# Sums of squares in three visits of TensorE, and ScalarE's squares ahead of x's fourth chunk

### What is the reference?

```python
def _rmsnorm(x, g):
    xf = x.astype(jnp.float32)
    y = xf * lax.rsqrt(jnp.mean(xf * xf, axis=-1, keepdims=True) + RMS_EPS)
    return (y * g.astype(jnp.float32)).astype(x.dtype)

def _attention_branch(h, w_in, w_out, cos, sin):
    proj = h @ w_in.astype(h.dtype)
    qkv = proj[..., :3 * N_GROUPS * ATTN_WIDTH].reshape(B, S, 3, N_GROUPS, N_HEADS, HEAD_DIM)
    q = _apply_rope(qkv[:, :, 0], cos, sin)
    k = _apply_rope(qkv[:, :, 1], cos, sin)
    ...

def reference(x, p, positions, ...):
    cos, sin = _rope_tables(positions)
    for i in range(DEPTH):
        h = _rmsnorm(x, pre_norm_g[i])
        ...
```

### Which lines change?

TensorE no longer sums after each chunk. Behind chunk 2 it does the second block's first three steps and then the sums of chunks 0 to 2, behind chunk 5 the sums of 3 to 5, behind chunk 7 those of 6 and 7. ScalarE squares chunks 0 to 2, with the second block's high part between them, before it waits for x's chunk 3; after that each square follows the next chunk's high part.

```diff
+        SUMMED_BEHIND = {2: (0, 1, 2), 5: (3, 4, 5), KC - 1: (6, 7)}
...
                         if k == 2:
-                            sum_squares(0)
-                            second_group(0)
-                            sum_squares(1)
-                            second_group(1)
-                        elif k > 2:
-                            sum_squares(k - 1)
-                    sum_squares(KC - 1)
-                    for k in range(2, KC):
+                            for early in range(3):
+                                second_group(early)
+                        if k in SUMMED_BEHIND:
+                            for chunk in SUMMED_BEHIND[k]:
+                                sum_squares(chunk)
+                    for k in range(3, KC):
                         second_group(k)
...
-                LAG = 2
-                for k in range(KC + LAG):
-                    if k == 3:
-                        w.act_hi(act, 1)
-                    if k < KC:
-                        act.wait_ge(s_x[k], 16)
-                        act.activation(h[0][:, k, :], x[k], ACT.Copy, scale=chan[:, PRE0, k:k + 1]).then_inc(s_hhi, 1)
-                    if k >= LAG:
-                        i = k - LAG
-                        wait(act, s_sum, i - 2)
-                        act.activation(squares[i % 3], x[i], ACT.Square).then_inc(s_sq, 1)
+                def high_part(k):
+                    act.wait_ge(s_x[k], 16)
+                    act.activation(h[0][:, k, :], x[k], ACT.Copy, scale=chan[:, PRE0, k:k + 1]).then_inc(s_hhi, 1)
+
+                def square(k):
+                    wait(act, s_sum, k - 2)
+                    act.activation(squares[k % 3], x[k], ACT.Square).then_inc(s_sq, 1)
+
+                for k in range(3):
+                    high_part(k)
+                square(0)
+                w.act_hi(act, 1)
+                for k in (1, 2):
+                    square(k)
+                for k in range(3, KC):
+                    high_part(k)
+                    if k > 3:
+                        square(k - 1)
+                square(KC - 1)
```

### What did one profiled run look like?

The page is one execution under the profiler, slowest core; times in us unless marked ns, Lnnn a source line. Parts: engine busy times, 40 slices in busy tenths (PEclk is TensorE's granted clock), DMA queues, the critical chain, the costliest instruction groups (busy, mean ns, idle before and its releaser), DMA issues. The chain is left out here.

```text
span 603.1 us, 12585 instructions; the slowest of 8 cores (601.9 to 603.1 us)
## 1 busy us (share of the span) xinstructions
PE 589.4 (98%) x4778; PEld 551.2 (91%) x4778; DVE 383.2 (64%) x967; ACT 267.3 (44%) x686; POOL 202.3 (34%) x227
## 2 busy tenths in 40 slices
PE   7999999999999999999999999999999999999898
PEld 6599899899999989989989989998889999998897
DVE  3758694596397387478469469472655054999634
ACT  5743344325316305414424425328653065698641
POOL 3328326316315335325424433300000011598110
PEclk9999999999999999999999999999999999999999
DMA  8855007106204304403501600625567948776681
GB/s 251 284 175 184 36 0 244 38 0 204 78 1 154 127 1 141 140 1 107 175 1 73 208 2 11 235 74 172 169 204 221 317 174 262 237 220 207 177 279 37
DMA packets 25020, 84.75 MB, mean 141 GB/s; under 512 B 3072, under 2 KB 4864, under 8 KB 24960
## 3 DMA queue, kind: packets, MB, share of 16 engines
q1 hardware_dynamic: 24960, 83.94, 43.1%
HBM read 83.41 MB, written 0.52 MB: 139 GB/s over the span
## 5 line engine op out<-in xcount | busy, mean ns | idle before, releaser
L148 PE MATMUL all_bank_p<-layer_h_hi,all_w_hi 128*128 128x336 f32 (+2 forms) x488 | 167.4, 343 | 1.0 <-DVE layer_h_lo L1134 1.0
L150 PE MATMUL all_bank_p<-layer_h_hi,all_w_lo 128*128 128x336 f32 (+2 forms) x488 | 161.3, 331 | 0.0
L149 PE MATMUL all_bank_p<-layer_h_lo,all_w_hi 128*128 128x336 f32 (+2 forms) x488 | 161.3, 330 | 0.0
L196 POOL TENSOR_TENSOR all_w_lo<-all_w_raw,all_w_hi 128x1024 fp32r<-128x1024 f32 x38 | 90.5, 2383 | 130.7 <-ACT all_w_hi L190 130.7
L148 PEld LDWEIGHTS all_bank_p<-layer_h_hi,all_w_hi 128*128 128x128 f32 x488 | 91.7, 188 | 10.0 <-issue 4.0
L150 PEld LDWEIGHTS all_bank_p<-layer_h_hi,all_w_lo 128*128 128x128 f32 x488 | 91.7, 188 | 5.8
L149 PEld LDWEIGHTS all_bank_p<-layer_h_lo,all_w_hi 128*128 128x128 f32 x488 | 91.8, 188 | 4.8
L837 ACT ACTIVATE at_x_or_values_and_prob<-at_x_or_values_and_prob,at_bias 128x520 f32<-128x520 f32 x32 | 23.4, 732 | 132.7 <-DVE at_bias L1090 132.7
L1025 DVE TENSOR_TENSOR at_rope_parts_or_mixed<-all_bank_p,all_sin 64x160 f32<-64x160 f32 (+3 forms) x120 | 70.2, 585 | 1.6
L1022 DVE TENSOR_TENSOR at_rope_parts_or_mixed<-all_bank_p,all_cos 128x512 f32<-128x512 f32 (+2 forms) x38 | 27.9, 734 | 44.3 <-PE all_bank_p L150 38.7
L527 PE MATMUL all_bank_p<-all_h_queries,all_w_raw 128*128 128x160 f32 x352 | 50.5, 300 | 0.0
(11 more groups left out here) (294 smaller groups left out, 1096.0 us busy)
## 6 DMA issues: line engine op xcount, KB each, us to landing
all_w_raw<-w SPq DMA_DIRECT2D x136, 512.0 KB, 5.6
all_w_raw<-xt SPq DMA_DIRECT2D x8, 512.0 KB, 3.7
at_x_or_values_and_prob<-xk SPq DMA_DIRECT2D x5, 512.0 KB, 9.4
all_h_queries<-xq SPq DMA_DIRECT2D x1, 640.0 KB, 12.2
all_cos<-xk SPq DMA_DIRECT2D x1, 512.0 KB, 13.4
all_sin<-xk SPq DMA_DIRECT2D x1, 512.0 KB, 14.0
at_deep_prob<-xk SPq DMA_DIRECT2D x1, 512.0 KB, 15.2
all_cos<-pw SPq DMA_DIRECT2D x1, 512.0 KB, 6.3
```

The costliest lines, as they stand in the source:

```text
L148: pe.matmul(out, lhs[0], rhs[0], start=first, stop=False)
L149: pe.matmul(out, lhs[0], rhs[1], start=False, stop=False)
L150: return pe.matmul(out, lhs[1], rhs[0], start=False, stop=last)
L196: eng.tensor_tensor(self.lo[n % NW][:], self.raw[SPLIT[n] % NRAW][:], f(self.hi[n % NW][:]), ALU.subtract).then_inc(self.s_lo, 1)
```

### How long did it take before?

| what | value |
|---|---|
| time, median of 3 runs | 605.78 us (605.02 to 606.04) |
| the profiled execution | 604.95 us, span 603.1 us (slowest core) |
| spans of the eight cores | 601.9 to 603.1 us |
| TensorE busy | 589.4 us (98%) |
| VectorE busy | 383.2 us (64%) |
| ScalarE busy | 267.3 us (44%) |
| GpSimd busy | 202.3 us (34%) |

### What was expected?

TensorE was taken to set the pace in the first 36 us and to be 98% busy later; four fewer visits save 1.2 us, about 0.3 us idling is lost, net gain 0.9 us: 604.9 us, range 603.9 to 605.9.

### What happened to the run time?

Run time stayed within half a per cent, down by 0.23%.

The changed kernel took 604.44 us (median), the kernel before 606.08 us in the same comparison: a ratio of 0.9977, 95% interval 0.9966 to 0.9988. That is 1.4 us faster, between 0.7 and 2.1. (The medians are over all executions; only those in which no die was held at a lower granted clock go into the ratio and the 1.4 us.) The profiled execution took 604.24 us, its span is 602.5 us on core 4, the slowest.

The account below looks back on a forecast made before the run.

Parts of the forecast that it names:

- The main cause: TensorE's sums of squares in the head: seven visits become three, each joined sum saves about 0.3 us, together 1.2 us.
- The counter-term: TensorE ahead of the second block: the first sum was partly free there; now TensorE idles about 0.3 us.
- It passes to the end: After the head: TensorE is 98% busy and hardly waits, so time saved should reach the end almost whole.
- the tables "move little": Rope tables on VectorE: ready at 34.2 us and moving little, still ahead of the first keys, done near 35.3 us.
- ScalarE's reordering was counted only as a delay: ScalarE in the head: x's fourth high part slips from 15.35 to about 17 us; fourth square waits for the first sum.
- let TensorE starve at the sixth chunk: Strongest opposing case: delays add up, TensorE starves at the sixth to eighth chunk by 1 to 2 us, kernel 606.6 us.
- within 0.2%: Whole kernel's time against before: within 0.2% given 0.60, faster by over 0.2% 0.34, slower by over 0.2% 0.06.

### Why the prediction held, and what it left out

The forecast was 604.9 us, 0.9 us less than before, with a range of 603.9 to 605.9; the kernel took 604.44. In the head, where the change acts, the measured gain is 0.95 us, from the first key matmul of x's third chunk to the spread of the tables (21.63 to 20.68 us, medians of eight cores).

**The main cause, forecast and shown.** TensorE goes into the sums of squares three times instead of seven; each going in and out is a visit. With all else as changed and the sums taken apart into seven visits again, the same stretch took 22.01 us, 1.33 us more: 0.33 us for each visit (the forecast said 0.3). In the trace a lone sum holds up the key matmuls for 0.76 us, a sum behind another for 0.43 to 0.46. In the rows the price lies at the ends of a visit: 0.09 us more on the way in, and on the way out 0.55 to 0.57 us from the last sum to the next key matmul, which then takes 0.50 us instead of 0.40. The sums use tiles of 32 columns, the key products tiles of 128. The Trainium skill (TensorEngine Tiling (Array Packing), Key Properties) says that "Changing tiling mode (not just tile) drains the TensorE". The trace agrees in that the price comes at each change and not between sums; how much of the 0.33 us is the drain, no run here tells apart. Two things in the trace bear on it. After the change a key matmul behind a plain wait, with no sum ahead, is slow as well (0.47 us for the third chunk's first, on core 4), so part of the price may be that of any pause. And the sums also differ from the keys in element type (float32 against float32r), but the spread, which lays out the tables and is float32 too, on all 128 columns, starts 0.15 us behind the last key matmul, the keys' own distance (35.52 to 35.67 us on core 4): on the way in the type alone adds nothing. For the way out this is not shown.

**The counter-term, forecast and shown.** Before, the first sum ran while TensorE waited for the second block of weights. With the changed kernel's first sum put back there, the stretch took 20.62 us: in that place it costs 0.39 us and not 0.76, so the change gave up 0.37 us (forecast 0.3). Together 4 x 0.33 - 0.37 = 0.95 us. Both terms were sized a little low, and the two misses partly cancel in the sum.

**It passes to the end, forecast and shown.** The tail behind the first spread is 566.8 to 567.0 us on every core of both kernels.

**Off in size: the tables "move little".** Counted from the third chunk's first matmul they are ready at 20.01 us instead of 19.58, 0.43 us later. The cause is ScalarE's wait of 1.00 us for the first sum ahead of squaring x's fourth chunk: the later high parts stand behind it, and VectorE's low parts and angles behind these. With the first sum put back ahead of the second block this wait was gone and the tables were ready at 19.49 us. Their lead over TensorE's spread shrank from 2.05 to 0.66 us, where the forecast had about 1.1 (35.3 less 34.2 us); with the sum put back it was 1.13. It still costs nothing, but the next gain of this kind beyond 0.66 us would wait for the tables.

**The step that missed: ScalarE's reordering was counted only as a delay.** The forecast feared that ScalarE's later high parts would let TensorE starve at the sixth chunk; that wait is real but small (0.16 us, on one of eight cores). What it did not see is that the joined visits need ScalarE's new order. With TensorE's three visits and ScalarE's old order the stretch was 20.66 us on a core whose data was on time, but 21.57 and 21.94 us on the two cores where x's fourth chunk came late, because the third chunk's square stood behind the wait for the fourth and TensorE idled in mid-visit. With one more weight block loaded ahead of the fourth chunk, so that it landed late, the three visits with ScalarE's old order took 21.84 us (median of the cores) and the whole change 20.67. ScalarE's new order with the seven old visits gained nothing (ratio 1.0002, 0.9990 to 1.0013). The kernel's time is that of its slowest core, so late cores count. By the time of the whole kernel alone this is not shown: three visits with ScalarE's old order came to a ratio of 0.9988 (0.9977 to 0.9998), the whole change to 0.9977 (0.9966 to 0.9988), and the two intervals overlap.

**The chances.** The likelier outcome was put at "within 0.2%"; the measured ratio is 0.23% below one, and its interval lies on both sides of that line, so which of the two outcomes came is not settled. Of the 1.4 us timed, 0.95 are shown in the trace. The other 0.45 are not settled: the interval reaches down to 0.7 us, so they may be scatter, and two of the eight cores before had a stretch longer by 0.12 and 0.20 us, with a late fourth chunk.

### What carries over to other kernels?

- When small matmuls of another shape are strewn among the large ones, count the visits and not only the work: read the price from the start of a lone one to the next large matmul, against the distance of two small ones in a row. But first look whether a visit lies in a wait that is there anyway; that one is better left alone. Here the changed kernel with its first sum put back into the old wait had the shortest stretch (20.62 us) and a longer lead of the tables (1.13 instead of 0.66 us).
- Work joined into fewer visits needs its inputs sooner as a set. An engine that prepares them in program order should do so ahead of any wait for data that the set does not need; compare all cores, since those with late data show it most.
- Where landing times scatter from core to core, measure a stretch from an event behind the landing. The difference of 0.95 us in 600 was clear to a few hundredths on most cores that way, while the timed ratio left it between 0.7 and 2.1. Look at the granted clock just ahead of the stretch as well: at 0.50 there, one core's stretch came out 0.46 us shorter.

### Unexpected in the hardware

In the run of the whole change with one more weight block ahead of x's fourth chunk, VectorE's two scalings of the tables took 2.94 us on core 5, where they took 0.76 us before and after, and TensorE waited 1.73 us for them (VectorE, GpSimd, then TensorE):

```profile
33.32 2.94 DVE L1173 TENSOR_TENSOR at_v_turned_in<-at_v_turned_in,at_x_or_values_and_prob 128x256 f32<-128x256 f32 x2
```

```profile
33.62 2.36 POOL L196 TENSOR_TENSOR all_w_lo<-all_w_raw,all_w_hi 128x1024 fp32r<-128x1024 f32 x1 [8.40 <-ACT all_w_hi L190]
```

```profile
36.40 0.89 PE L651 MATMUL all_bank_t<-at_v_turned_in,at_x_or_values_and_prob 128*128 128x256 f32 x3 [1.73 <-DVE at_v_turned_in L1173]
```

The rows point at GpSimd. It began the low part of the third weight block at 33.62 us, 0.30 us behind the start of VectorE's pair, and ended at 35.98; VectorE ended 0.28 us later. On the other 63 cores of the eight traced executions it began 0.50 us or more behind, and there the pair took 0.76 or 0.77 us. So VectorE's second scaling seems to have been held up by GpSimd's operation, which got in between the two. That is argued from one core, and GpSimd's times are rough in this profile; no run moves that operation alone.

The change brought the two operations closer. Before, GpSimd began 0.99 or 1.00 us behind the pair's start on seven of eight cores, after the change 0.50 to 0.53 us on seven of eight (on core 4):

```profile
34.77 2.45 POOL L196 TENSOR_TENSOR all_w_lo<-all_w_raw,all_w_hi 128x1024 fp32r<-128x1024 f32 x1 [8.40 <-ACT all_w_hi L190]
```

With the first sum put back ahead of the second block it was 0.97 to 1.00 us again. Core 5 also shows the use of the tables' lead: its tables were 2.39 us later than with the whole change, of which a lead of 0.66 us hid little; 2.05 us would, by these numbers, have hidden most of it.
